# The FFN's gate: a PSUM copy beside the tanh, and two products on VectorE

## The edit

ScalarE reads the gate's bank twice: a Copy into `gs` (which takes the place of `sg`) and the Tanh into `th`. The bank is then free. VectorE has no operation at the gate tile any more. At the up tile it multiplies `gs` by the up projection in PSUM, in place, which frees that bank, and then writes `aT` = (`th` + 1) * `gs` from SBUF. A new semaphore `v_at` counts `aT`; it replaces `v_y` for the matmuls that read `aT` and for the reuse of `th` and `gs`.

```diff
@@ -360,7 +360,7 @@
     aT = ar.alloc([128, 22, 512], BF16, "aT")
     tmw = nc.alloc_sbuf_tensor_at("tmw", [128, 8, 512], F32, offset=ar.cur - 22 * 1024)
     th = [ar.alloc([128, 512], F32, "th") for _ in range(2)]
-    sg = [ar.alloc([128, 512], F32, "sg") for _ in range(2)]
+    gs = [ar.alloc([128, 512], F32, "gs") for _ in range(2)]
     ost = [ar.alloc([128, 512], F32, "ost") for _ in range(2)]
     NW = 6
     wr = [ar.alloc([128, 2048], BF16, "wr") for _ in range(NW)]
@@ -402,7 +402,7 @@
         if kind in LASTPART and part == LASTPART[kind]:
             key = (kind, j, a)
             YG[key] = len(YG)
-            if kind == "rms":
+            if kind in ("rms", "fg"):
                 na += 1
                 YA[key] = na
                 emptied.append(("a", na))
@@ -501,8 +501,9 @@
         pe_s, a_exp, v_acc, pe_pv, v_raw = sem("pe_s"), sem("a_exp"), sem("v_acc"), sem("pe_pv"), sem("v_raw")
         v_ach, v_hilo, v_rec, p_att = sem("v_ach"), sem("v_hilo"), sem("v_rec"), sem("p_att")
         pe_y, v_y, a_y = sem("pe_y"), sem("v_y"), sem("a_y")
-        p_mt, a_sq2, p_ss, a_rs, v_tm, a_mod, a_th = (sem("p_mt"), sem("a_sq2"), sem("p_ss"), sem("a_rs"), sem("v_tm"),
-                                                      sem("a_mod"), sem("a_th"))
+        p_mt, a_sq2, p_ss, a_rs, v_tm, a_mod, a_gs = (sem("p_mt"), sem("a_sq2"), sem("p_ss"), sem("a_rs"), sem("v_tm"),
+                                                      sem("a_mod"), sem("a_gs"))
+        v_at = sem("v_at")
         block = st.enter_context(nc.Block())
 
         NQK = len(QK)
@@ -940,7 +941,7 @@
                     o = (part if kind == "fg" else 8 + part) * 128
                     mm = tensor.matmul(out, lhsT=w[:, o:o + 128], rhs=mt[part][:, :], start=part == 0, stop=last)
                 else:
-                    pe.wait_ge(v_y, YV["fu", j, part])
+                    pe.wait_ge(v_at, j * 22 + part + 1)
                     mm = tensor.matmul(out, lhsT=w[:, part % 11 * 128:(part % 11 + 1) * 128], rhs=aT[:, part, :], start=part == 0, stop=last)
                 if last:
                     mm.then_inc(pe_y, 1)
@@ -1176,7 +1177,7 @@
                     act.wait_ge(pe_y, g + 1)
                     act.wait_ge(v_tm, 8 * j)
                     scalar.activation(out=rs[:, :], in_=bank[6 + g % 2], func=AF.Ln, scale=1.0 / D, bias=EPS).then_inc(a_y, 1)
-                    act.wait_ge(a_y, j + 1)
+                    act.wait_ge(a_y, YA["rms", j, 0])
                     scalar.activation(out=rs[:, :], in_=rs[:, :], func=AF.Exp, scale=-0.5).then_inc(a_rs, 1)
                 elif kind == "mod":
                     act.wait_ge(v_tm, 8 * j + a + 1)
@@ -1187,9 +1188,9 @@
                     g = YG["fg", j, a]
                     u = j * 22 + a
                     act.wait_ge(pe_y, g + 1)
-                    if u >= 2:
-                        act.wait_ge(v_y, YV["fg", (u - 2) // 22, (u - 2) % 22])
-                    scalar.activation(out=th[u % 2][:, :], in_=bank[6 + g % 2], func=AF.Tanh, scale=0.5).then_inc(a_th, 1)
+                    act.wait_ge(v_at, u - 1)
+                    scalar.activation(out=gs[u % 2][:, :], in_=bank[6 + g % 2], func=AF.Copy).then_inc(a_gs, 1)
+                    scalar.activation(out=th[u % 2][:, :], in_=bank[6 + g % 2], func=AF.Tanh, scale=0.5).then_inc(a_y, 1)
                 elif kind == "store":
                     u = j * 8 + a
                     act.wait_ge(v_y, YV["fo", j, a])
@@ -1430,7 +1431,7 @@
                         dve.wait_ge(a_mod, u - 3)
                     tt(tm[a % 4][:, :], x1[a][:, :], rs[:, :], ALU.mult).then_inc(v_tm, 1)
                     continue
-                if kind not in LASTPART or part != LASTPART[kind] or kind == "rms":
+                if kind not in LASTPART or part != LASTPART[kind] or kind in ("rms", "fg"):
                     continue
                 g = YG[kind, j, a]
                 p = bank[6 + g % 2]
@@ -1459,17 +1460,16 @@
                 elif kind == "wo":
                     dve.wait_ge(d_x1, 128 * (j + 1))
                     stt(x1[a][:, :], p, gh[:, a:a + 1], x1[a][:, :], ALU.mult, ALU.add).then_inc(v_y, 1)
-                elif kind == "fg":
-                    u = j * 22 + a
-                    dve.wait_ge(a_th, u + 1)
-                    stt(sg[u % 2][:, :], th[u % 2][:, :], 1.0, p, ALU.add, ALU.mult).then_inc(v_y, 1)
                 elif kind == "fu":
                     u = j * 22 + a
-                    dve.wait_ge(v_y, YV["fg", j, a])
+                    dve.wait_ge(a_gs, u + 1)
+                    tt(gs[u % 2][:, :], gs[u % 2][:, :], p, ALU.mult).then_inc(v_y, 1)
+                    dve.wait_ge(v_y, YV["fu", j, a])
+                    dve.wait_ge(a_y, YA["fg", j, a])
                     dve.wait_ge(p_mt, 8 * (j + 1))
                     if j > 0:
                         dve.wait_ge(pe_y, YG["fo", j - 1, 7] + 1)
-                    tt(aT[:, a, :], sg[u % 2][:, :], p, ALU.mult).then_inc(v_y, 1)
+                    stt(aT[:, a, :], th[u % 2][:, :], 1.0, gs[u % 2][:, :], ALU.add, ALU.mult).then_inc(v_at, 1)
                 else:
                     u = j * 8 + a
                     dve.wait_ge(d_out[u % 2], 16 * (u // 2))
```

## The computation

```python
D_MODEL = 1024; BATCH = 8; SEQ = 4096; FFN_HIDDEN = 2816

def swiglu(h, w_ffn_in, w_ffn_out):
    gate, up = jnp.split(h @ w_ffn_in, 2, axis=-1)
    return (jax.nn.silu(gate) * up) @ w_ffn_out

def reference(x, ...):
    ...
        x = x + g_m * y
        x = x + g_f * swiglu(modulate(rmsnorm(x, norm_ffn[i]), sh_f, sc_f), w_ffn_in[i], w_ffn_out[i])
    return x
```

## Where the time went without the edit

| | |
|---|---|
| time, median of 3 runs | 4067.41 us (4065.78 to 4115.11) |
| the profiled execution: time, span | 4070.57 us, 4069.0 us |
| spans of the 8 cores | 4041.1 to 4069.0 us |
| granted TensorE clock of the cores, mean | 0.941 to 0.945 |
| busy PE / VectorE / ScalarE / GpSimd | 3483.6 / 2840.4 / 2313.4 / 695.4 us (86 / 70 / 57 / 17%) |
| PE on the chain that ended last | 65% of the span |
| VectorE, ScalarE on that chain | 9%, 8% |

### One profiled run, no edit

How to read it: one execution, slowest core, us unless ns; L and a number is a source line. 1 busy time by engine, 2 the same in 40 slices (tenths; PEclk the granted TensorE clock), 3 DMA queues, 4 the chain that set the end, 5 groups by cost and what they waited for, 6 DMA issues and landing times.

```text
span 4069.0 us, 56147 instructions; the slowest of 8 cores (4041.1 to 4069.0 us)
## 1 busy us (share of the span) xinstructions
PE 3483.6 (86%) x15260; PEld 1479.4 (36%) x15260; DVE 2840.4 (70%) x3024; ACT 2313.4 (57%) x3030; POOL 695.4 (17%) x694
## 2 busy tenths in 40 slices
PE   4688778867768758889989989989989999999989
PEld 1333333423323322234434434434434433443434
DVE  1655555638788876787787787788788788788732
ACT  1666666659789867655455455455455446446410
POOL 2333343210101000130030030040040040030030
PEclk7899999988889879999999999999999999999989
DMA  9566665566657649543343352352252252252264
GB/s 219 143 192 187 181 171 162 164 189 200 198 167 217 192 133 125 114 132 94 109 142 91 101 154 87 91 167 81 89 176 76 94 177 71 92 175 75 90 191 136
DMA packets 282560, 573.98 MB, mean 141 GB/s; under 512 B 46960, under 2 KB 137456, under 8 KB 270384
## 3 DMA queue, kind: packets, MB, share of 16 engines
q1 hardware_dynamic: 213872, 402.33, 33.0%
q0 software_dynamic: 32192, 111.43, 12.7%
q10 hardware_dynamic: 36192, 56.64, 4.5%
HBM read 480.08 MB, written 137.63 MB: 152 GB/s over the span
## 4 chain that ended last, share of the span: by engine, by line
PE 65%; DVE 9%; ACT 8%; issue 7%; DMA 7%; POOL 2%; SPq 1%; another core or an unknown queue 1%; ACTq 1%; DVEq 0%; POOLq 0%
PE psq L941 15%; PE psq L896 10%; PE psq L877 10%; PE psq L944 7%; PE psq L787 6%; PE psq L839 3%; PE psq L850 3%; ACT pt L1156 3%; PE psq L931 3%; PE psq L934 2%; PE psq L928 2%; DMA wf<-WT 2%; DVE acc L1203 2%; DVE xco L1209 2%; PE psq L803 1%
## 5 line engine op out<-in xcount | busy, mean ns | idle before, releaser
L1156 ACT ACTIVATE pt<-psq 128x1024 bf16<-128x1024 f32 x1088 | 1095.0, 1022 | 742.4 <-PE psq L877 709.5
L1203 DVE TENSOR_TENSOR acc<-acc,pt 128x1024 f32<-128x1024 f32 x912 | 1158.5, 1270 | 258.9 <-ACT pt L1156 243.9
L896 PE MATMUL psq<-pt,Vt 128*128 128x512 bf16 x2176 | 665.2, 388 | 72.2 <-ACT pt L1156 71.8
L941 PE MATMUL psq<-mt,wr 128*128 128x512 bf16 x2816 | 685.7, 380 | 23.6 <-DVE aT L1203 10.0
L877 PE MATMUL psq<-qh,KT 128*128 128x512 bf16 x2176 | 665.6, 388 | 1.1 <-ACT to L1094 1.1
L787 PE MATMUL psq<-hT,wi 128*128 128x512 bf16 (+1 forms) x2016 | 484.4, 397 | 41.0 <-DMA wi<-w_in 33.9
L941 PEld LDWEIGHTS psq<-mt,wr 128*128 128x128 bf16 x2816 | 271.9, 98 | 375.0 <-issue 60.5
L944 PE MATMUL psq<-aT,wr 128*128 128x512 bf16 x1408 | 339.2, 379 | 21.3 <-DVE ost L1209 16.2
L896 PEld LDWEIGHTS psq<-pt,Vt 128*128 128x128 bf16 x2176 | 201.7, 99 | 376.4 <-issue 174.4
L839 PE MATMUL psq<-xcb,gw 128*128 128x512 bf16 (+1 forms) x936 | 227.3, 386 | 123.2 <-ACT abuf L1118 81.3
L850 PE MATMUL psq<-hf,wf 128*128 128x512 bf16 x1024 | 269.5, 419 | 70.8 <-DMA wf<-WT 42.6
(11 more groups left out here) (139 smaller groups left out, 4072.6 us busy)
## 6 DMA issues: line engine op xcount, KB each, us to landing
wr<-WFI SPq DMA_DIRECT2D x176, 512.0 KB, 3.8
wr<-WFO SPq DMA_DIRECT2D x128, 352.0 KB, 3.2
wf<-WT SPq DMA_DIRECT2D x128, 256.0 KB, 4.5
wm<-w_mod SPq DMA_DIRECT2D x24, 1024.0 KB, 18.1
xc<-XC POOLq DMA_DIRECT2D x10, 2176.0 KB, 11.8
t<-qg SPq DMA_DIRECT2D x320, 64.0 KB, 2.0
wr<-WOL SPq DMA_DIRECT2D x64, 320.0 KB, 4.8
rb<-RD POOLq DMA_DIRECT2D x64, 256.0 KB, 5.0
```

The source lines that it names most:

```text
L896: mm = tensor.matmul(bank[4 + n % 2], lhsT=Vt[:, kc, (h // 4) * 128:(h // 4 + 1) * 128], rhs=pt[i % 4][:, half * 512:(half + 1) * 512], st ...
L941: mm = tensor.matmul(out, lhsT=w[:, o:o + 128], rhs=mt[part][:, :], start=part == 0, stop=last)
L1156: scalar.activation(out=pt[i % 4][:, :], in_=pair[i % 2][:, :], func=AF.Exp, scale=SCL).then_inc(a_exp, 1)
L1203: return vector.tensor_tensor(out=out, in0=a, in1=b, op=op)
```

## On the chip

Run time went up by 0.53%.

| | before | after |
|---|---|---|
| time, median of 9 runs each | 4068.21 us | 4092.51 us |
| ratio, 95% interval | 1 | 1.0053 (1.004 to 1.0067) |
| busy PE / VectorE / ScalarE of the slowest core | 3483.6 / 2840.4 / 2313.4 us | 3509.9 / 2834.8 / 2395.3 us |
| PE on the chain that ended last | 65% | 59% |
| VectorE, ScalarE on that chain | 9%, 8% | 12%, 9% |

The account below looks back on a forecast made before the run. The prediction took TensorE to set the pace where the change acts. Plus 10 to 15 us for the copy, less 8 to 12 us of VectorE relief, nothing in the last block: plus 3, about 4070 us, range 4048 to 4094.

Parts of the forecast that it names:

- The copy's place: ScalarE beside attention: a copy ahead of the exp makes waits in some 51 of 154 tiles, plus 10 to 15 us.
- The relief on VectorE: VectorE, no longer standing still for the tanh, gives back 8 to 12 us of aT, sg and late-exp waits.
- The last block: Last token block, which has no exps: gains nothing.
- the 3 us of eight matmuls: Gate's PSUM bank: emptied after about 1.2 us instead of 1.3 us, neither near the 3 us of eight matmuls.

## Review

### Why the prediction missed the direction of one term and still held the time

**Main cause.** The copy adds about half a microsecond ahead of the next exp in ScalarE's queue, in each of the 154 hidden tiles that run beside attention. The value matmuls wait 12.8 us more for exps. The late exps also make VectorE's sums late, and with them the FFN's products queued behind the sums, so PE's FFN gate and up matmuls wait 12.5 us more for their banks. At an up tile of core 3 the sum began 0.50 us and the product 0.49 us later than before, counted from the gate tile's first ScalarE operation, and the gap ahead of PE's first matmul in the freed bank grew from 0.26 to 0.67 us. With the copy left out, the changed kernel took 0.9981 (0.997 to 0.9992) of the time before instead of 1.0053 (1.004 to 1.0067), with +0.5 and -1.0 us in place of +12.8 and +12.5. With a copy that nobody reads added to the kernel before, it took 1.0112 (1.006 to 1.0165); the value matmuls waited 13.2 us more there, and 11.8 us of that kernel's loss are in the last block, where no exp runs and the copy only holds the gate's bank longer.

**The copy's place, right.** The prediction said that the tanh stands ahead of an exp and that the copy would make this a wait of PE, 10 to 15 us in all. It was 12.8 us (median of the cores). It was to come from some 51 tiles at 0.2 to 0.3 us each, which comes to much the same sum. The places are fewer and less even: beside the FFN tiles of one block, core 3 has six places that change by more than 0.08 us, by 0.69, 0.09, 0.31, 0.09, 0.09 and 0.30 us: 1.56 us, times 7 blocks 10.9 us. The largest one is the first gate tile of the block, where ScalarE loads the tanh's table (1.28 us) and no slack was left: PE waited 0.66 us there before and 1.34 us after. The Trainium skill ("ScalarE: Activation LUTs", section "What ACT_TABLE_LOAD costs") gives 186 ns + 0.833 ns per element for an ACTIVATE with immediate scale and bias, and an overlap of about 93 ns between two in a row; that is an estimate of 0.52 us of delay for 512 elements. The trace agrees nearly: the copy took 597 ns, and the tanh began 0.50 us after it.

**The relief on VectorE, wrong; this is the step that failed.** The prediction gave back 8 to 12 us, because VectorE would no longer wait for the tanh: up to the whole 10.7 us that the FFN matmuls waited for `aT` and `sg`, and some of the late exps. But the tanh was not what held these products. Most of that wait is one of 1.4 us in each block, and VectorE comes to it without a pause (from 2209.53 us on in this place). The kernel before, core 3:

```profile
2215.13 0.68 DVE L1209 SCALAR_TENSOR_TENSOR sg<-th,psq 128x512 f32<-128x512 f32 x1
...
2216.86 0.68 DVE L1203 TENSOR_TENSOR aT<-sg,psq 128x512 bf16<-128x512 f32 x1
...
2217.79 0.38 PE L941 MATMUL psq<-mt,wr 128*128 128x512 bf16 x1 [1.42 <-DVE aT L1203]
```

`sg` shows no wait for the tanh here; VectorE is still working off the end of a head's sum. Without the copy but with VectorE's new order this wait was still there, 1.62 us long, and the FFN matmuls beside attention gained 1.0 us in all. Where VectorE did stand still for the tanh (130.1 us beside attention), it had time to spare: without that wait it stood still for the exp instead, 310.7 us against 193.6 us. So there was next to nothing to give back, and with the copy ahead of the exp the term came out at +12.5 us for the FFN matmuls. With copy and tanh behind the exp they gained 4.9 us and the value matmuls 5.8 us.

**The last block, wrong.** The prediction had it gain nothing, since a bank's turn of 1.2 or 1.3 us is far from "the 3 us of eight matmuls". That was 8 x 380 ns, a matmul's duration; but matmuls follow one another at 216 ns when nothing holds them (2.16 us from one pair of value matmuls to the next with ten matmuls to a round, where PE doesn't wait), so eight take 1.73 us. The kernel before, core 3, in its last block:

```profile
3986.96 0.60 ACT L1192 ACTIVATE th<-psq 128x512 f32<-128x512 f32 x1 [3.08 <-PE psq L941]
3987.66 0.69 DVE L1209 SCALAR_TENSOR_TENSOR sg<-th,psq 128x512 f32<-128x512 f32 x1 [1.94 <-ACT th L1192]
...
3990.64 0.60 ACT L1192 ACTIVATE th<-psq 128x512 f32<-128x512 f32 x1 [3.08 <-PE psq L941]
```

The kernel after, same core, last block:

```profile
3998.12 0.60 ACT L1192 ACTIVATE gs<-psq 128x512 f32<-128x512 f32 x1 [2.45 <-PE psq L942]
3998.61 0.59 ACT L1193 ACTIVATE th<-psq 128x512 f32<-128x512 f32 x1
...
4001.57 0.60 ACT L1192 ACTIVATE gs<-psq 128x512 f32<-128x512 f32 x1 [2.37 <-PE psq L942]
```

From gate tile to gate tile it was 3.68 us before (3990.64 - 3986.96) and is 3.45 us after (4001.57 - 3998.12), which is 16 x 0.216 us: before, PE waited 0.23 us per pair of gate and up tile for tanh and product to leave the gate's bank. Over 22 pairs that is 5 us, and 4.9 us were measured. The gain was there in every kernel in which ScalarE alone frees the bank, with the copy (-4.9) and without it (-5.4).

**The sum.** Predicted were +12 for the copy, -10 for the relief and 0 for the last block, about +3 us and 4070 us. Measured were +12.8, +12.5 and -4.9, in all +19.9 us of the last stage in the traces and 21.6 us by the ratio. The time, 4092.51 us, lay inside the range of 4048 to 4094 us by 1.5 us. It did so by luck: the relief was off by more than 20 us, and the 5 us overlooked in the last block took some of that back.

### What to carry to other kernels

Price a new operation on an engine that is half idle by what stands behind it in that engine's queue, not by its busy time: the same copy cost 25 us of PE's time beside attention (12.8 + 12.5) ahead of the exp, and none that shows behind it. Idle time that an engine spends waiting is no saving until one has seen what the engine waits for next: VectorE's 130.1 us for the tanh only moved to the exp. The Trainium skill ("Perfetto Trace Analysis", section "Optimizing Scalar/DVE Operations") says that moving some work to ScalarE may make sense when VectorE is saturated. No run here tests that, as VectorE was busy 70% of the time and kept both its operations; but one more operation on a ScalarE that was busy 57% of the time lost, until copy and tanh were put behind the next exp (0.9947 against 1.0053).

To judge whether a PSUM bank comes free in time, use the spacing of matmul starts in the trace (216 ns), not the duration that their rows give (380 ns).

### What the runs showed of the hardware that was not expected

- The copy ran ahead of the table load and needed none: 2117.73 copy, 2118.35 load, 2119.64 tanh. The Trainium skill ("ScalarE: Activation LUTs", section "Table sets: the hidden batching unit") says that copies are in every set, and the trace agrees for the set that was loaded here. The copy in front of the table load started the load 0.6 us later, and that cost the value matmuls more than any other of the six places beside a block's FFN tiles (0.69 us).
- The load took 1.28 us, and the tanh began 1.29 us after the load had. The same page's section on the load's cost adds a drain of about 1.38 us to it; no such gap stands in this trace, and the measurement decides.
- A wait of PE repeated every gate tile (0.23 us in the last block before) doesn't show in the rows of waits at all; only the distance between two gate tiles gave it away.
